# Gate/up weights as the stationary operand in double expert passes of 224 tokens

### What is the reference?

```python
gu = xblk @ w_gu[e] + b_gu[e]            # (128, 1024) @ (1024, 2048)
gate = jnp.minimum(gu[:, 0::2], SWIGLU_LIMIT)
up = jnp.clip(gu[:, 1::2], -SWIGLU_LIMIT, SWIGLU_LIMIT)
act = (up + 1.0) * gate * jax.nn.sigmoid(SWIGLU_ALPHA * gate)
yb = act @ w_dn[e] + b_dn[e]             # (128, 1024) @ (1024, 1024)
y = y.at[row_tok].add(yb * row_w[:, None])
```

### Which lines change?

A double pass holds 224 tokens (128 + 96) where it held 256. In it the gate/up items take 128 weight columns as the stationary operand and move the 224 tokens, gate columns and up columns apart, so that the result has features on the partitions; the bias is added on VectorE as a scalar of each partition, and nothing of the activations is turned. The down projection keeps its form. Weights are split into gate and up columns as they are rounded, with a read of stride 2, in all passes. Block B is turned at the head of a double pass, and not at all for a single one. Routing makes the turned bias with 16 transposes more. The bias operand of single passes has 128 rows where it had 64.

```diff
-NPASS = CAP // (2 * P)
+WIDE = 224
+NPASS = -(-CAP // WIDE)
...
+            pe.wait_ge(ev("bgu_ready"), 1)
+            for c in range(KD):
+                for g in range(2):
+                    o = (2 * c + g) * E
+                    last = t.transpose(ps[:, 2, o:o + E], bgu[0:E, 2 * c * P + g:2 * (c + 1) * P:2], ident[0:E, 0:E])
+            last.then_inc(ev("biasT_ps"), 1)
...
-        xhi, xlo = ([sb(f"{n}{b}", [P, KD, P], R32) for b in "AB"] for n in ("xhi", "xlo"))
-        sg, am = ([sb(f"{n}{b}", [P, 2, PC // 2]) for b in "AB"] for n in ("sg", "am"))
-        u_ = [sb(f"u{b}", [P, PC // 2]) for b in "AB"]
-        ahi, alo = ([sb(f"{n}{b}", [P, KD, P], R32) for b in "AB"] for n in ("ahi", "alo"))
+        xhi, xlo = (sb(n, [P, KD, WIDE], R32) for n in ("xhi", "xlo"))
+        sg, am = (sb(n, [P, 2, PC // 2]) for n in ("sg", "am"))
+        u_ = sb("u", [P, PC // 2])
+        gw_, uw, sgw, amw = (sb(n, [P, 2, WIDE]) for n in ("gww", "uww", "sgww", "amww"))
+        ahi, alo = (sb(n, [P, KD, WIDE], R32) for n in ("ahi", "alo"))
         y_ = [sb(f"y{b}", [P, D]) for b in "AB"]
-        pick = sb("pick", [2 * E, P], R32)
+        pick = sb("pick", [P, P], R32)
...
+        def taken(n):
+            if n % NI >= 2 * NPIECE:
+                return raw[:, n % NRAW]
+            return raw[:, n % NRAW].rearrange("p k (f t) -> p k t f", t=2)
+        def placed(parts, n):
+            if n % NI >= 2 * NPIECE:
+                return parts[:, n % NHL]
+            return parts[:, n % NHL].rearrange("p k (t f) -> p k t f", t=2)
...
-                pool.wait_ge(ev("x_trans"), ps_ * 4 + 4)
+                pool.wait_ge(ev("xA_trans"), ps_ * 2 + 2)
+                pool.wait_ge(ev("xB_trans"), ps_ * 2 + 2)
                 turn()
-                gather()
+                gather(nb)
...
                     last_item = kh == 1 and p >= NPIECE
                     for part in range(3):
                         if n < 2:
-                            pe.wait_ge(ev("x_lo" if part == 2 else "x_hi"), ps_ * 4 + 2 * b + n + 1)
+                            pe.wait_ge(ev("xA_lo" if part == 2 else "xA_hi"), ps_ * 2 + n + 1)
                         elif n >= 8 and part != 1:
                             pe.wait_ge(ev("a_lo" if part == 2 else "a_hi"), ps_ * 8 + (4 if kh == 0 else 8))
                         for k in range(KH):
                             kk = kh * KH + k
-                            last = t.matmul(o, (lo if part == 2 else hi)[:, kk],
+                            last = t.matmul(o, (left_lo if part == 2 else left_hi)[:, kk, cols(b)],
                                             (wlo if part == 1 else whi)[:, n % NHL, k],
...
+                def wide(n):
+                    p, kh = ITEMS[n]
+                    if n == 6:
+                        pe.wait_ge(ev("ug_made"), ps_ * 8 + 2)
+                    for part in range(3):
+                        if n < 2:
+                            pe.wait_ge(ev("xA_lo" if part == 2 else "xA_hi"), ps_ * 2 + n + 1)
+                            pe.wait_ge(ev("xB_lo" if part == 2 else "xB_hi"), ps_ * 2 + n + 1)
+                        w = wlo if part == 1 else whi
+                        x = xlo if part == 2 else xhi
+                        for c in range(2):
+                            for g in range(2):
+                                f = g * (PC // 2) + c * P
+                                for k in range(KH):
+                                    last = t.matmul(mm_bank(p, c)[:, g * WIDE:(g + 1) * WIDE], w[:, n % NHL, k, f:f + P],
+                                                    x[:, kh * KH + k], start=kh == 0 and part == 0 and g == 0 and k == 0,
+                                                    stop=kh == 1 and part == 2 and k == KH - 1, skip_group_check=True)
+                    last.then_inc(ev("mm_done"), 2)
...
+                if nb == 1:
+                    pe.sem_inc(ev("xB_trans"), 2)
+                else:
+                    pe.sem_inc(ev("a_trans"), 8)
+                    x_transposes(ps_, 1)
...
+                    if nb == 2 and n < 8:
+                        wide(n)
+                        continue
+                    if nb == 2 and n == 9:
+                        pe.wait_ge(ev("ug_made"), ps_ * 8 + 6)
                     for b in range(nb):
                         item(n, b)
-                    if n in TURNED:
+                    if nb == 1 and n in TURNED:
                         a_transposes(TURNED.index(n))
                     if n == 10:
                         pe.wait_ge(ev("gathered"), (ps_ + 1) * 32 + 32)
                         pe.wait_ge(ev("a_lo"), ps_ * 8 + 8)
                         turn()
-                    if n >= 10:
-                        x_transposes(ps_ + 1, n - 10)
-            pe.sem_inc(ev("x_trans"), 4)
+                        x_transposes(ps_ + 1, 0)
...
-                a.copy(whi[:, n % NHL], raw[:, n % NRAW]).then_inc(ev("hi_made"), 1)
+                a.copy(placed(whi, n), taken(n)).then_inc(ev("hi_made"), 1)
...
+                if nb == 1:
+                    act.sem_inc(ev("xB_hi"), 2)
+                else:
+                    x_split(ps_, 1)
...
                     if n in (1, 3, 5, 7):
                         p = n // 2
-                        for b in range(nb):
-                            act.wait_ge(ev("mm_done"), ps_ * 24 + 2 * n + b + 3)
-                            step(a.activation(sg[b][:, p % 2], mm_bank(p, b)[:, 0:PC:2], ACT.Sigmoid, scale=ALPHA),
-                                 "sg_made", b, nb)
+                        if nb == 1:
+                            act.wait_ge(ev("mm_done"), ps_ * 24 + 2 * n + 4)
+                            a.activation(sg[:, p % 2], mm_bank(p, 0)[:, 0:PC // 2], ACT.Sigmoid, scale=ALPHA)\
+                                .then_inc(ev("sg_made"), 2)
+                        else:
+                            act.wait_ge(ev("g_made"), ps_ * 8 + 2 * p + 2)
+                            a.activation(sgw[:], gw_[:], ACT.Sigmoid, scale=ALPHA).then_inc(ev("sg_made"), 2)
...
+                            act.wait_ge(ev("a_made"), ps_ * 8 + 2 * p + 2)
+                            a.copy(ahi[:, 2 * p:2 * p + 2], amw[:]).then_inc(ev("a_hi"), 2)
                     if n >= 10:
-                        x_split(ps_ + 1, n - 10)
+                        if n == 10:
+                            x_split(ps_ + 1, 0)
...
-                v.tensor_copy(pick[:], pickf[:, bass.ds(e, 1)].broadcast_to([2 * E, P])).then_inc(ev("picked"), 1)
...
+                v.tensor_copy(pick[:], pickf[:, bass.ds(e, 1)].broadcast_to([P, P])).then_inc(ev("picked"), 1)
...
+                def wide_gated(p):
+                    dve.wait_ge(ev("mm_done"), ps_ * 24 + 2 * (2 * p + 1) + 4)
+                    for c in range(2):
+                        at = 2 * (2 * p + c)
+                        v.tensor_scalar(gw_[:, c], mm_bank(p, c)[:, 0:WIDE], biasT[:, at, bass.ds(e, 1)], LIMIT,
+                                        ALU.add, ALU.min).then_inc(ev("g_made"), 1)
+                        v.tensor_scalar(uw[:, c], mm_bank(p, c)[:, WIDE:2 * WIDE], biasT[:, at + 1, bass.ds(e, 1)], LIMU,
+                                        ALU.add, ALU.min).then_inc(ev("u_made"), 1)
+                    dve.wait_ge(ev("g_made"), ps_ * 8 + 2 * p + 2)
+                    dve.wait_ge(ev("u_made"), ps_ * 8 + 2 * p + 2)
+                    v.scalar_tensor_tensor(uw[:], uw[:], 2.0 - LIMU, gw_[:], ALU.max, ALU.mult).then_inc(ev("ug_made"), 2)
+                def wide_product(p):
+                    dve.wait_ge(ev("sg_made"), ps_ * 8 + 2 * p + 2)
+                    dve.wait_ge(ev("ug_made"), ps_ * 8 + 2 * p + 2)
+                    v.tensor_tensor(amw[:], sgw[:], uw[:], ALU.mult).then_inc(ev("a_made"), 2)
+                def wide_rest(p):
+                    dve.wait_ge(ev("a_hi"), ps_ * 8 + 2 * p + 2)
+                    v.tensor_tensor(alo[:, 2 * p:2 * p + 2], amw[:], ahi[:, 2 * p:2 * p + 2].bitcast(F32), ALU.subtract)\
+                        .then_inc(ev("a_lo"), 2)
...
+                    if nb == 2 and n in (3, 5, 7, 9):
+                        wide_rest((n - 3) // 2)
+                    if nb == 2 and n in (1, 3, 5, 7):
+                        wide_gated(n // 2)
+                    if nb == 2 and n in TURNED:
+                        wide_product(TURNED.index(n))
+                    if n == 10:
+                        x_rest(ps_ + 1, 0)
...
```

More of the change, by code:

```diff
@@ L1164, in from_routing, with routing @@
         npass = sb("npass", [1, 2, E], I32)
-        bparts = sb("bparts", [2 * E, 2 * FF], R32)
-        pickf = sb("pickf", [2 * E, E])
+        bparts = sb("bparts", [P, 2 * FF], R32)
+        pickf = sb("pickf", [P, E])
         eps2 = sb("eps2", [P, 1])
-        routing(nc, ins, d, lg, ident, ev, npass, bparts, pickf, eps2)
-        experts(nc, ins, d, ident, ev, npass, bparts, pickf)
+        biasT = sb("biasT", [P, 2 * KD, E])
```

(170 more changed lines are left out.)

15 lines of the change are left out of this document (removed).

### What does the profiler show before the change?

The page is one execution under the profiler, slowest core; times in us unless marked ns, Lnnn a source line. Parts: engine busy times, 40 slices in busy tenths (PEclk is TensorE's granted clock), DMA queues, the critical chain, the costliest instruction groups (busy, mean ns, idle before and its releaser), DMA issues. The chain is left out here.

```text
span 3340.6 us, 44055 instructions
## 1 busy us (share of the span) xinstructions
PE 3011.3 (90%) x14276; PEld 2457.8 (74%) x14277; DVE 1762.5 (53%) x2202; ACT 1536.6 (46%) x1936; POOL 691.8 (21%) x605
## 2 busy tenths in 40 slices
PE   6979979799797997489999999999999999999995
PEld 5978869788697886267777777777777677777774
DVE  3263123540235502476656886677665885755564
ACT  3443133541235511065454774566544774544464
POOL 4421214313144030410011211122101111111010
PEclk9968989779897798589999999999999999999997
DMA  4202433115231033486656996789665995755574
GB/s 107 79 26 63 133 102 105 29 39 158 83 100 52 26 112 126 170 288 220 214 189 201 333 336 198 245 271 320 211 228 187 320 326 200 262 185 193 186 266 163
DMA packets 398988, 589.08 MB, mean 176 GB/s; under 512 B 29632, under 2 KB 177600, under 8 KB 398816
## 3 DMA queue, kind: packets, MB, share of 16 engines
q1 hardware_dynamic: 376800, 536.07, 48.0%
q0 software_dynamic: 22080, 51.58, 6.0%
HBM read 552.51 MB, written 52.87 MB: 181 GB/s over the span
## 5 line engine op out<-in xcount | busy, mean ns | idle before, releaser
L1669 DVE TENSOR_TENSOR wlo<-raw,whi 128x2048 fp32r<-128x2048 f32 x389 | 889.4, 2291 | 329.0 <-ACT whi L1617 328.6
L1617 ACT CAST whi<-raw 128x2048 fp32r<-128x2048 f32 x389 | 741.1, 1910 | 158.9 <-DMA raw<-exp_w_gu 80.1
L406 POOL TENSOR_TENSOR ring_parts<-ring,ring_parts 128x1024 fp32r<-128x1024 f32 x120 | 287.0, 2397 | 716.5 <-ACTq L725 716.5
L1557 PE MATMUL eps<-whi,xhiA 128*128 128x512 f32 x1024 | 305.8, 421 | 33.2 <-ACT xhiB L1623 14.2
L927 PE MATMUL ps<-xrow_parts,ring_parts 128*128 128x384 f32 x1728 | 320.6, 338 | 0.7 <-ACTq L729 0.7
L1480 POOL DMA_INDIRECT sum_rows<-yA,toA x33 | 53.5, 1623 | 1215.1 <-ACT yB L1653 802.6
L927 PEld LDWEIGHTS ps<-xrow_parts,ring_parts 128*128 128x128 f32 x1728 | 300.7, 188 | 4.2 <-issue 1.5
L1557 PE MATMUL eps<-wlo,xhiA 128*128 128x512 f32 x1024 | 283.6, 400 | 0.0
L1557 PE MATMUL eps<-whi,xloA 128*128 128x512 f32 x1024 | 280.0, 396 | 0.0
L750 ACT CAST ring_parts<-ring 128x1024 fp32r<-128x1024 f32 x120 | 125.7, 1048 | 314.7 <-DMA ring<-w_in 309.8
L1557 PEld LDWEIGHTS eps<-whi,xhiA 128*128 128x128 f32 x1024 | 178.1, 191 | 87.9 <-issue 44.5
(11 more groups left out here) (368 smaller groups left out, 4671.4 us busy)
## 6 DMA issues: line engine op xcount, KB each, us to landing
raw<-exp_w_gu SPq DMA_DIRECT2D x261, 1024.0 KB, 5.8
raw<-exp_w_down SPq DMA_DIRECT2D x128, 1024.0 KB, 5.6
ring<-w_in SPq DMA_DIRECT2D x120, 512.0 KB, 3.8
ring<-w_out SPq DMA_DIRECT2D x12, 1024.0 KB, 7.6
xrow<-rows SPq DMA_DIRECT2D x7, 1536.0 KB, 7.7
ring<-w_branch_hg SPq DMA_DIRECT2D x12, 512.0 KB, 3.4
ring<-w_branch_ml SPq DMA_DIRECT2D x12, 512.0 KB, 3.4
h_rows<-region SPq DMA_DIRECT2D x3, 1536.0 KB, 12.4
```

The source lines that it names most:

```text
L406: g.tensor_tensor(lo_part(n), raw_part(n), hi_part(n).bitcast(F32), ALU.subtract)\
L1557: last = t.matmul(o, (lo if part == 2 else hi)[:, kk], (wlo if part == 1 else whi)[:, n % NHL, k], start=kh == 0 and part == 0 and k == 0, ...
L1617: a.copy(whi[:, n % NHL], raw[:, n % NRAW]).then_inc(ev("hi_made"), 1)
L1669: v.tensor_tensor(wlo[:, n % NHL], raw[:, n % NRAW], whi[:, n % NHL].bitcast(F32), ALU.subtract)\
```

### What were the times without the change?

| | |
|---|---|
| measured, median of 3 runs | 3344.61 us (3342.06 to 3344.81) |
| profiled execution, span | 3340.6 us |
| busy over the span | TensorE 3011.3 us (90%), weight loads 2457.8 (74%), VectorE 1762.5 (53%), ScalarE 1536.6 (46%) |
| 1980 to 2062 us (double pass) | TensorE busy 80.93 of 82.00 us, VectorE 49.97, ScalarE 40.43, DMA share 0.66, granted clock 1.00 |
| 2065 to 2107 us (single pass) | TensorE busy 38.97 of 42.00 us, VectorE 33.80, ScalarE 31.25, DMA share 0.96, granted clock 1.00 |
| gate/up matmuls, hi x hi | block A 1024, block B 480 (32 to a pass and block) |
| 384-column fp32r matmuls of the first stage | 16 start in 2.77 us |

### What was expected?

TensorE was taken to bound double passes, weights single ones. A double pass: 74.9 - 1.3 - 4.2 - 1.8 + 2.4 = 70 us, or 71; with single passes and routing, net about 70 us saved: 3275 us, range 3225 to 3345.

### What happened to the run time?

The edit hardly moved the run time (+0.47%).

The changed kernel takes 3359.51 us (median of 4 runs, 3357.11 to 3360.31) where the kernel before took 3344.71 in the same job: a ratio of 1.0047, interval 1.0032 to 1.0061. It is slower by 0.5%.

What follows compares the result with a forecast made beforehand.

Steps and rivals of the forecast that it cites:

- the down projection was taken as it was: Down items of a double pass: the forecast's sum had no term for them or for waiting on activations.
- Matmuls with stationary weights bring almost nothing: Gate/up items of double passes: 48 matmuls at 111 ns, 5.3 us an item against 5.5; eight items save 1.3 us.
- Bias matmuls and transposes gone, 6 us a pass: Double passes: eight bias matmuls go, saving 4.2 us, and 16 transposes of activations, about 1.8 us.
- The late block B: Head of a double pass: first matmul waits about 3.4 us, against 1 before; 2.4 us added, pass 71 with clock drop.
- Single passes and routing: Single passes lose block B's turning but wait for weights, saving 5 to 10 us in all; routing about 5 us longer.
- Half rate for short matmuls: Gate/up rival: 224 columns take 191 ns, an item 9.2 us, kernel about 3700 us; slower by any cause 0.17.
- one more pass: Expert stage, smaller risk: an expert with 225 to 256 tokens gets one more pass; no size or own chance given.
- The read of stride 2: Weight split, smaller risk: the stride-2 read of the weights on VectorE; no size or own chance given.

### Why was the prediction wrong?

The forecast was 3275 us, faster by 2%; the kernel took 3359.5, slower by 0.5%.

A pass works through 12 weight items: eight of gate/up (items 0 to 7, two to each of four pieces of activations) and four of the down projection (items 8 to 11). Items 8 and 9 need the first half of the activations, item 10 is the first that needs all of them. A double pass has two blocks of tokens, A and B; its head is the time from the last down matmul of the pass before to its first gate/up matmul.

**The main cause: a ring of two in-order engines falls behind TensorE, and item 10 waits for it.** In a double pass the bias, sigmoid, product, rounding and rest of each piece now go back and forth between VectorE and ScalarE. In program order a 2.0 us cast and a 2.3 us subtraction of a weight item stand between sigmoid and product, and another two between rounding and rest. The ring needs 11.9 us a piece, TensorE 10.7, and the last piece's rest comes 17 us after its matmuls with 11 us of work to cover it. TensorE waits 1.1 and 2.7 us at item 10, and over the 4 us behind the second wait the mean granted clock is 0.57. The down items went from 23.6 to 29.1 us, 15 times, 82 us. With only these steps moved ahead of the weight items, in both engines, they took 23.2 us and the kernel 3282.3 us instead of 3359.5. In a double pass (1998 to 2072 us) VectorE is busy 41.3 and ScalarE 32.7 of 74 us; it was a chain, not a load.

The Trainium skill, "TensorE: Matmul & The Clock Gate", section "Architectural detail: the array is 16× 32×32, not 1× 128×128", says that ScalarE's and VectorE's queues are strict first in, first out. The trace agrees: the input of the last rest was there at 2055.8 us, but the rest (0.62 us) started at 2059.9, when the subtraction in front of it had waited 2.6 us for its cast and run its 2.3.

**The step that failed is that the down projection was taken as it was.** The prediction's sum for a double pass had a term for the matmuls, the bias, the transposes and the head of the pass, and none for the time from a piece's last matmul to its activations; it put that at nothing without giving a reason. The waits that it brings cost 77 us over the kernel: without them the kernel took 3282.3 us, 7 from the forecast. In the program of the kernel before no weight item stood between the copy of the activations and their rest, nor between sigmoid and product; the change put one at each place. The busy shares of the page before (VectorE 50 of 82 us, ScalarE 40) do not show this.

**Matmuls with stationary weights bring almost nothing: right.** Forecast 111 ns each, 5.3 us an item against 5.5; measured 112 ns and 5.36.

**Bias matmuls and transposes gone, 6 us a pass: right.** Where no clock drop lies in them, the eight gate/up items of a double pass take 42.95 us (read with block B turned early, as no double pass of the changed kernel is free of a drop), against 50.39 before: 7.4 less, where 1.3 + 4.2 + 1.8 = 7.3 had been forecast.

**The late block B: right, with the clock's part low.** The change turns block B at the head of the double pass instead of in the pass before. Forecast were 2.4 us more at the head, and up to 1 us for the clock. Measured: head 1.71 to 4.07 us, 2.4 more, and 1.7 us lost in the first 32 matmuls at a mean granted clock of 0.67. With block B turned in the pass before, the kernel took 3320.6 instead of 3359.5 us, though each single pass then takes 1.1 us more. The table load that stands in this gap is 1.28 us in the trace; the Trainium skill, "ScalarE activation tables: per-element evaluation and per-set limits", section "What a function is on this engine", states 1283 ns for one, and the trace agrees.

**Single passes and routing: right.** Sixteen single passes took 0.7 us less each and the first pass, a single one too, 2.6 us more: 8.6 us less in all, against 5 to 10 forecast. The routing matmuls of the bias rows started 5.1 us later (1362.3 to 1367.4), as forecast, but the first gate/up matmul came 6.4 us earlier, as only block A is gathered and turned ahead of it (with both blocks early again it came at 1434.2, not 1427.0); this second half was not in the forecast.

**Of the named risks none came as named.** Half rate for short matmuls would have meant 191 ns at 224 columns; it is 112. No expert got one more pass: there are 32, as before. The read of stride 2 had been named for VectorE; it costs on ScalarE: the cast takes 2.04 us instead of 1.90, the subtraction 2.29 as before. Without it (gate and up columns are then mixed in the activations) the changed kernel took 3343.6 us, 16 less.

**A reading.** The double pass from which the sum starts is 74.8 us in the trace (1990.27 to 2065.07), not 74.9, and the mean of all is 75.9; the forecast rests on differences, so this does not move it.

With both stalls taken out the kernel took 3240.7 us, below the 3275 forecast. The forecast had 36 us for the late block B in it (15 times 2.4), so roughly 3239 without: the sum of what the change removes was sound, and of what it adds the larger part was missed.

### What carries over to other kernels?

When work moves from the engine that sets the time to two that look half idle, draw the chain of one piece through them in program order, with everything that stands between its steps, and compare its period with the time in which the busy engine makes a piece. Do short steps that somebody waits for in one run, ahead of long ones that are made five items early. And an operand needed by the first matmul of a pass should be made before the boundary of the loop, since in these kernels 0.9 to 1.0 us of issue and a table load of 1.28 us stand behind it.

### What did the runs show of the hardware?

At a granted clock of 1.00, fp32r matmuls of 128 and of 224 columns start at the same distance, 111 and 112 ns, those of 384 and 512 at 173 and 229 ns. The line through the last two reaches 112 ns at some 245 columns; that the count of columns stops mattering below that is an estimate. That the weight load is the floor was argued from this, not tried by itself.

The bias matmul of single passes became cheaper when its operand grew from 64 to 128 rows. A single pass before, and after:

```profile
2069.76 1.08 PE L1557 MATMUL eps<-whi,xloA 128*128 128x512 f32 x4
2070.77 0.50 PE L1564 MATMUL eps<-bparts,pick 64*128 64x512 f32 x1
2071.20 1.19 PE L1557 MATMUL eps<-whi,xhiA 128*128 128x512 f32 x4
```

```profile
2077.03 1.09 PE L1603 MATMUL eps<-whi,xlo 128*128 128x512 f32 x4
2077.96 0.39 PE L1610 MATMUL eps<-bparts,pick 128*128 128x512 f32 x1
2078.18 1.09 PE L1603 MATMUL eps<-whi,xhi 128*128 128x512 f32 x4
```

From the four matmuls in front to the four behind it is 1.15 us, where it was 1.44, and the next four need 0.93 instead of 1.03: some 0.4 us less for each bias matmul. The rows are the only change in that matmul, but no run tried them alone.

A gap of 3.3 us on TensorE cost another 1.7 us at a mean granted clock of 0.67. This is no rule for every gap. In the kernel before seven single passes wait 3.0 us for their first activations: in six the mean clock of the next 5 us is 0.66 or less, in one (2077.25 us) it is 1.00. In the changed kernel the clock fell behind all 15 waits of 2.7 us before item 10; with the weights read in their own order it fell behind 10 of 15 waits of 2.55 us.
